# Silu into the product buffers, tanh into the norms: their room becomes a weight landing place, and the fourth band head lies over the products

**Trace summary.** One profiled execution on the slowest core, in us unless ns is written; L12 is line 12 of the kernel. 1 busy time (PEld: TensorE's weight loads), 2 busy tenths in 40 slices (PEclk: granted clock), 3 DMA queues, 4 the chain that ended last, 5 costly groups with the idle time before them and its releaser, 6 DMA issues.

```text
span 783.3 us, 8041 instructions; the slowest of 8 cores (777.1 to 783.3 us)
## 1 busy us (share of the span) xinstructions
PE 743.5 (95%) x3170; PEld 502.7 (64%) x3170; DVE 314.2 (40%) x434; ACT 259.0 (33%) x347; POOL 165.7 (21%) x80
## 2 busy tenths in 40 slices
PE   3999999999999999999999998999999999999775
PEld 2788788888888888878766644788443344633221
DVE  3753214433311333343667768987013112221101
ACT  4642223323212232234337685786000002310001
POOL 0174453554443544444000000000000000000000
PEclk9999999999999999999999999999999999999998
DMA  8993333323323231011892699999999999999993
GB/s 240 328 323 113 114 110 106 108 82 106 102 87 108 84 105 30 25 55 54 232 343 96 187 336 300 289 325 333 330 344 317 341 315 344 325 332 340 316 342 98
DMA packets 47604, 165.74 MB, mean 212 GB/s; under 512 B 6224, under 2 KB 6352, under 8 KB 47568
## 3 DMA queue, kind: packets, MB, share of 16 engines
q1 hardware_dynamic: 46320, 163.99, 65.0%
q10 hardware_dynamic: 1248, 1.25, 0.6%
HBM read 164.96 MB, written 0.26 MB: 211 GB/s over the span
## 4 chain that ended last, share of the span: by engine, by line
PE 84%; DMA 9%; DVE 4%; ACT 1%; issue 1%; SPq 1%; DVEq 0%; ACTq 0%
PE bank L1350 16%; PE bank L1352 16%; PE bank L1351 16%; PE bank L1422 7%; PE bank L1397 7%; PE bank L1409 5%; PE bank L1436 5%; DMA raw_early<-weights_dram 4%; PE bank L1466 3%; DMA h<-weights_dram 3%; PE bank L1440 2%; DMA raw_ring<-weights_dram 2%; PE bank L1514 1%; PE bank L1515 1%; PE bank L1481 1%
## 5 line engine op out<-in xcount | busy, mean ns | idle before, releaser
L1350 PE MATMUL bank<-hg_hi,w_hi 128*128 128x512 f32 x416 | 164.7, 396 | 12.7 <-DVE w_lo L436 12.7
L1352 PE MATMUL bank<-hg_hi,w_lo 128*128 128x512 f32 x416 | 162.6, 391 | 0.0
L1351 PE MATMUL bank<-hg_lo,w_hi 128*128 128x512 f32 x416 | 162.6, 391 | 0.0
L436 POOL TENSOR_TENSOR w_lo<-raw_early,w_hi 128x1024 fp32r<-128x1024 f32 x30 | 75.0, 2506 | 109.3 <-ACT w_hi L540 109.2
L1350 PEld LDWEIGHTS bank<-hg_hi,w_hi 128*128 128x128 f32 x416 | 78.6, 189 | 30.0 <-issue 13.3
L1351 PEld LDWEIGHTS bank<-hg_lo,w_hi 128*128 128x128 f32 x416 | 78.6, 189 | 17.2 <-issue 1.0
L1352 PEld LDWEIGHTS bank<-hg_hi,w_lo 128*128 128x128 f32 x416 | 78.5, 189 | 16.6
L436 POOL TENSOR_TENSOR w_lo<-raw_first,w_hi 128x1024 fp32r<-128x1024 f32 (+1 forms) x27 | 62.8, 2327 | 77.6 <-ACT w_hi L540 77.6
L898 DVE TENSOR_TENSOR tmp<-bank,norms 128x512 f32<-128x512 f32 x44 | 30.2, 691 | 118.3 <-PE bank L1352 118.2
L1350 PE MATMUL bank<-act_hi,w_hi 128*128 128x512 f32 x176 | 68.7, 390 | 1.3 <-DVE act_lo L959 1.3
L1352 PE MATMUL bank<-act_hi,w_lo 128*128 128x512 f32 x176 | 68.5, 389 | 0.0
(11 more groups left out here) (252 smaller groups left out, 962.0 us busy)
## 6 DMA issues: line engine op xcount, KB each, us to landing
raw_early<-weights_dram SPq DMA_DIRECT2D x93, 512.0 KB, 13.1
raw_act<-weights_dram SPq DMA_DIRECT2D x48, 512.0 KB, 13.7
raw_ring<-weights_dram SPq DMA_DIRECT2D x46, 512.0 KB, 15.2
raw_hg<-weights_dram SPq DMA_DIRECT2D x40, 512.0 KB, 11.1
raw_more<-weights_dram SPq DMA_DIRECT2D x30, 512.0 KB, 15.9
h<-weights_dram SPq DMA_DIRECT2D x24, 512.0 KB, 19.0
raw_first<-weights_dram SPq DMA_DIRECT2D x22, 512.0 KB, 3.8
raw_first<-weights_dram SPq DMA_DIRECT2D x8, 384.0 KB, 19.1
```

The source lines that it names most:

```text
L436: unit.tensor_tensor(lo[:, cols], raw(b)[:, cols], hi[:, cols].bitcast(F32), ALU.subtract).then_inc(done, 1)
L1350: nc.tensor.matmul(dst, hi, x_hi[:, k, :], start=(k == 0), stop=False)
L1351: nc.tensor.matmul(dst, hi, x_lo[:, k, :], start=False, stop=False)
L1352: mm = nc.tensor.matmul(dst, lo, x_hi[:, k, :], start=False, stop=(k == k_tiles - 1))
```

**Old kernel.**

- median of 3 runs: 784.16 us (784.01 to 784.17)
- profiled execution: 785.45 us
- its span on the slowest core: 783.3 us (all cores 777.1 to 783.3)
- TensorE busy: 743.5 us (95%)
- VectorE / ScalarE / GpSimd busy: 314.2 / 259.0 / 165.7 us
- chain that ended last: PE 84%, DMA 9%, DVE 4%
- HBM read: 164.96 MB

**Task.**

```python
def swiglu(x, w_gu, w_down):
    g, u = jnp.split(x @ w_gu, 2, axis=-1)
    return (jax.nn.silu(g) * u) @ w_down

# rg_lru_block: in-projection, convolution, gates r and i, then
    log_a = -LRU_C * r * jax.nn.softplus(-a_param.astype(jnp.float32))
    a = jnp.exp(log_a)
    mult = jnp.sqrt(-jnp.expm1(2.0 * log_a))
    u = mult * (i * xc.astype(jnp.float32))
    _, hseq = lax.associative_scan(combine, (a, u), axis=1)
    return (hseq.astype(h.dtype) * gate) @ w_out

# reference: DEPTH = 2, D_MODEL = 1024, D_FF = 2816, SEQ = 512
    for layer in range(DEPTH):
        h = h + 0.5 * swiglu(rmsnorm(h, ffn_norm[layer, 0]), ffn_w_gu[layer, 0], ffn_w_down[layer, 0])
        hn = rmsnorm(h, mix_norm[layer])
        if layer < N_A_LAYERS:
            h = h + rg_lru_block(hn, ...)
        else:
            h = h + swa_sink_attention(hn, k_band, v_band, ...)
        h = h + 0.5 * swiglu(rmsnorm(h, ffn_norm[layer, 1]), ffn_w_gu[layer, 1], ffn_w_down[layer, 1])
        if layer == N_A_LAYERS - 1:
            k_band, v_band, valid = shared_kv(h, kv_norm, w_kv, pos)
    return rmsnorm(h, final_norm)
```

**Change tried.** The 128x1024 buffer for silu is given up: the Silu of the second SwiGLU goes into gu, which VectorE then multiplies in place, that of the third and fourth into sq, and the turned probabilities of the attention too. Of the two tanh buffers one is left; odd tiles use the second norm buffer. What follows them moves so that raw_more has 4 places and raw_first 8, with other lifetimes. The fourth head of the first round lies over the end of the products and is made in step 3 of the projection; later fourth heads stay in po.

```diff
@@ -113,9 +113,9 @@
 VIEWS = (19376, 8192, 16384, 13096)
 
 
-RAW_PLACES = {"early": [(-1, N_BLOCKS)] * RAW_EARLY, "more": [(-1, N_BLOCKS)] * 3,
-              "first": [(-1, until) for until in (GATE[0], GATE[1], LRU0 + 2, GATE[0], GATE[1], GATE[0],
-                                                  LRU0 + 2, XB[2], LRU0 + 2)],
+RAW_PLACES = {"early": [(-1, N_BLOCKS)] * RAW_EARLY, "more": [(-1, N_BLOCKS)] * 4,
+              "first": [(-1, until) for until in (GATE[0], GATE[1], LRU0 + 2, GATE[0], GATE[1], LRU0 + 2, LRU0 + 2,
+                                                  LRU0 + 2)],
               "act": [(LRU0 - 1, N_BLOCKS)] * 8, "prefix": [(LRU0, N_BLOCKS)] * 4, "hg": [(XB[DT - 1], N_BLOCKS)] * 8} | {"slot" + str(n): [(LAST_IN_SLOT[n], N_BLOCKS)] * 2 for n in range(RING)}
 
 
@@ -232,11 +232,11 @@
             hg_lo = sb("hg_lo", [P, DT * S], F32R, where=part)
             act_hi = sb("act_hi", [P, DT * S], F32R, where=part)
             act_lo = sb("act_lo", [P, DT * S], F32R, where=part)
-            raw_more = sb("raw_more", [P, 3, BLK], where=part)
+            raw_more = sb("raw_more", [P, 4, BLK], where=part)
             lru_i = sb("lru_i", [P, 4, S], where=part)
             band_g = sb("band_g", [P, DT, BAND], where=part)
             lru_r = sb("lru_r", [P, 4, S], where=part)
-            th = sb("th", [P, 2, S], where=part)
+            th_even = sb("th_even", [P, S], where=part)
             lru_x = sb("lru_x", [P, 4, S], where=part)
             xpad = sb("xpad", [P, 2, CONV - 1 + S + 1], where=part)
 
@@ -246,15 +246,14 @@
             raw_ring = sb("raw_ring", [P, 2 * RING, BLK], where=part)
             raw_hg = sb("raw_hg", [P, 8, BLK], where=part)
             raw_act = sb("raw_act", [P, 8, BLK], where=part)
-            sb("before_first", [P, 3 * BLK], where=part)
-            raw_first = sb("raw_first", [P, 9, BLK], where=part)
+            sb("before_first", [P, 4 * BLK], where=part)
+            raw_first = sb("raw_first", [P, 8, BLK], where=part)
 
         taken[0] = overlaid
         with ExitStack() as part:
-            sb("before_products", [P, 27 * BLK], where=part)
+            sb("before_products", [P, 28 * BLK], where=part)
             products = sb("products", [P, FT * BAND], where=part)
             po = sb("po", [P, D], where=part)
-            silu_t = sb("silu_t", [P, 2, S], where=part)
             gu = sb("gu", [P, 2, S], where=part)
             sqs = sb("sqs", [P, 2, BAND], where=part)
             sqd = sb("sqd", [P, 2, 2, CHUNK], where=part)
@@ -279,7 +278,8 @@
         stat = products[:, own_end + BLK + 2 * BAND:own_end + BLK + 2 * BAND + 56].rearrange("p (a r n) -> p a r n", a=2, r=7)
         score_scale = products[:, own_end + BLK + 2 * BAND + 56:own_end + BLK + 2 * BAND + 58]
         last_rstd = sqd[:, 0, :, :]
-        prob_turned = silu_t[:, :, :].rearrange("p a (u t) -> p a u t", t=BAND)
+        prob_turned = sq[:, :, :].rearrange("p a (u t) -> p a u t", t=BAND)
+        th = (th_even[:, :], sqsum)
         q_turned = po[:, 0:DT * CHUNK].rearrange("p (k t) -> p k t", t=CHUNK)
         gained = tmp[:, :, :].rearrange("p (n a) s -> p n (a s)", n=2).rearrange("p n (k t) -> p n k t", t=BAND)
 
@@ -447,8 +447,10 @@
             return rounded(at, BLK)
 
         def band_head(b):
-            n = BAND_SPLITS.index(b) % HEAD_SLOTS
-            return band_heads[:, n, :] if n < 3 else rounded(address["po"], BLK)
+            n = BAND_SPLITS.index(b)
+            if n % HEAD_SLOTS < 3:
+                return band_heads[:, n % HEAD_SLOTS, :]
+            return rounded(address["po"] - BLK if n < HEAD_SLOTS else address["po"], BLK)
 
         def split_behind(b):
             return [n for n in SPLITS if SPLIT_BEHIND[n] == b]
@@ -600,8 +602,8 @@
 
             def first_tap(t):
 
-                if t in (0, 2):
-                    wait_left(act, 6 + t // 2)
+                if t < 4:
+                    wait_left(act, (5, 6, 6, 7)[t])
                 if t >= 4:
 
                     act.wait_ge(w_used, GATE[(t - 4) // 2] + 1)
@@ -637,7 +639,7 @@
                     act.wait_ge(lru_m2, t - 1)
                 act.wait_ge(gate_drained, 4 * (t // 2) + t % 2 + 1)
                 r = lru_r[:, t % 4, :]
-                for dst, fn, row in ((th[:, t % 2, :], ACT.Tanh, 10), (asq[t], ACT.Exp, 3), (r, ACT.Exp, 11)):
+                for dst, fn, row in ((th[t % 2], ACT.Tanh, 10), (asq[t], ACT.Exp, 3), (r, ACT.Exp, 11)):
                     if row == 3 and t in SQUARED_ON_DVE:
                         continue
                     nc.scalar.activation(dst, r, fn, bias=lc[:, row, t:t + 1],
@@ -712,12 +714,14 @@
                 n = BAND_SPLITS.index(b)
                 if n >= HEAD_SLOTS:
                     act.wait_ge(w_used, BAND_SPLITS[n - HEAD_SLOTS] + 1)
+                    act.wait_ge(proj_turned, 2)
                 elif n < 3:
                     act.wait_ge(conv_done, DT)
                     act.wait_ge(lru_gated, DT)
                     act.wait_ge(w_used, GATE[-1] + 1)
                 else:
-                    act.wait_ge(proj_turned, 2)
+                    act.wait_ge(lru_scanned, DT)
+                    act.wait_ge(gate_turned, 2)
                 act.wait_ge(raw_loaded[PLACE[b]], 16 * LOADS[b])
                 nc.scalar.activation(band_head(b), raw(b), ACT.Copy).then_inc(band_w_rounded, 1)
 
@@ -733,7 +737,7 @@
                 if i == A_END[p]:
                     act.wait_ge(w_used, first + i + 1)
                     nc.scalar.activation(po[:, 0:HALF], bank[4][:, :], ACT.Copy).then_inc(proj_copied_a, 1)
-                if p == 0 and i < 3:
+                if p == 0 and i < HEAD_SLOTS:
                     round_band_weights(BAND_SPLITS[i])
                 if i == (blocks - 5 if p == len(PROJ) - 1 else min(A_END[p] + 5, blocks - 1)):
                     if p == 0:
@@ -743,7 +747,6 @@
             def projection_end(p):
                 if p == 0:
                     round_band_x(1)
-                    round_band_weights(BAND_SPLITS[3])
                 squares(p, 1)
 
             def squares(p, half):
@@ -764,7 +767,7 @@
                     act.wait_ge(w_used, b + 1)
                     act.wait_ge(rs_ready, M_FFN[f] + 1)
                     column = rs[:, M_FFN[f]:M_FFN[f] + 1]
-                    nc.scalar.activation(silu_t[:, c % 2, 0:cols], bank[2 * (c % 2)][:, 0:cols], ACT.Silu,
+                    nc.scalar.activation(gu[:, c % 2, 0:cols], bank[2 * (c % 2)][:, 0:cols], ACT.Silu,
                                          scale=column).then_inc(g_drained, 1)
 
                 def turned_products(b):
@@ -779,7 +782,8 @@
                                                  .rearrange("p (k t) -> p k t", t=BAND), ACT.Copy
                                                  ).then_inc(products_ready, 1)
                         else:
-                            nc.scalar.activation(silu_t[:, c % 2, 0:cols // 2].rearrange("p (k t) -> p k t", t=CHUNK),
+                            act.wait_ge(own_summed, SUMS[p - 1])
+                            nc.scalar.activation(sq[:, c % 2, 0:cols // 2].rearrange("p (k t) -> p k t", t=CHUNK),
                                                  bank[6 + c % 2][:, 0:cols]
                                                  .rearrange("p (k a t) -> p k a t", a=2, t=CHUNK)[:, :, 0],
                                                  ACT.Silu).then_inc(own_silu, 1)
@@ -1018,7 +1022,7 @@
                     dve.wait_ge(lru_squared, SQUARED_ON_DVE.index(t) + 1)
                 else:
                     dve.wait_ge(lru_decay, DECAYS[t] + 2)
-                nc.vector.scalar_tensor_tensor(m2[t], asq[t], 1.0, th[:, t % 2, :], ALU.add,
+                nc.vector.scalar_tensor_tensor(m2[t], asq[t], 1.0, th[t % 2], ALU.add,
                                                ALU.mult).then_inc(lru_m2, 1)
                 dve.wait_ge(lru_decay, DECAYS[t + 1])
                 starts = lru_r[:, t % 4, :].rearrange("p (c s) -> p c s", s=CHUNK)[:, :, 0]
@@ -1054,7 +1058,7 @@
                                         .rearrange("p (k t) -> p k t", t=BAND), ALU.mult).then_inc(y_product, 1)
 
 
-            wait_left(dve, 8)
+            wait_left(dve, 7)
             nc.vector.memset(xpad[:, :, 0:CONV - 1], 0.0)
             dve.wait_ge(tables_loaded, 16)
             split_weights(XB[0])
@@ -1155,7 +1159,7 @@
                     add_half(p, 0)
                 if i == (blocks - 4 if p == len(PROJ) - 1 else A_END[p] + 6):
                     sum_squares(p, 0)
-                if p == 0 and 1 <= i < 4:
+                if p == 0 and 1 <= i <= HEAD_SLOTS:
                     rest_of_band_weights(BAND_SPLITS[i - 1])
 
             def projection_end(p):
@@ -1168,7 +1172,6 @@
                 add_half(p, 1)
                 if p == 0:
                     rest_of_band_x(1)
-                    rest_of_band_weights(BAND_SPLITS[3])
                 if A_END[p] + 6 >= blocks:
                     sum_squares(p, 0)
```

(4 more changed lines are left out.)

**After the run.** The edit hardly moved the run time (-0.35%).

The changed kernel takes 0.9965 of the time before, 95% interval 0.9955 to 0.9976: 2.7 us faster (1.9 to 3.5) of 784.12 us; its median is 781.79 us. The forecast was 1.85 us. Executions in which some cores of one die had a lower granted clock (here one of seven, 832.9 us at 0.90 to 0.94) are left out of every ratio.

A forecast was written before the change was run, and what follows sets the result against it. The prediction took the weight stream to bound the kernel from about 450 us on. It summed 784.16 - 1.55 (landing place) - 0.3 (earlier fourth head) = 782.3 us, in a range of 780.8 to 784.1.

The forecast's parts named there:

- From about 450 us on the weight stream sets the time: From about 450 us to the end: TensorE ends starved, with the 16 DMA engines full at 338 GB/s mid-phase.
- One more place is worth one block, 1.55 us: Saturated phase: one added landing place leaves 524,288 bytes less to move at 338 GB/s, 1.55 us off the end.
- It is worth that because the block lands ahead of the standstill at 415 to 434 us: Before the saturated phase: one more 512 KB block can land before the stream stands still with every place taken.
- The fourth head counts 0.3 us: Handover where TensorE idled 1.45 us: making the head inside the projection frees places sooner, put at 0.3 us.
- The low rate at 485 us: 485 to 490 us: 224 GB/s against 338, about 1.7 us lost, of which part may come back.
- Silu and tanh in other buffers cost what they did: Silu into gu and tanh into the norms: no change in cost was claimed.
- The way to the other side: Recurrence: fewer short-lived places and new waits hold up TensorE or stream; about 784.8 us, chance of slower 0.07.

**Why the direction was right and one term too small.**

The change made the kernel 2.7 us faster (ratio 0.9965, interval 0.9955 to 0.9976); 1.85 us had been forecast, 1.55 for the landing place and 0.3 for making the fourth rounded weight block (the head) sooner.

The main cause of the gain: between about 476 and 500 us, at the handover from the recurrence's output projection to the second SwiGLU, the weight stream has almost nothing queued. Each load is issued 0.02 us after TensorE has used the block 40 places back, and it lands 5 to 6 us after its issue, against 19 us at 640 to 700 us. So what starts a load sooner there brings the end forward, and the change does that twice: one more place lets each load start one block sooner, and TensorE passes the handover 1.50 us sooner. By 520 us the changed kernel had moved 1.05 MB more than the one before (84.5 against 83.4 MB, mean of 8 cores, one execution each), 3.2 us at 331 GB/s. From about 510 us the queue is long enough to keep the engines full although loads still wait for TensorE until some 605 us, and the lead is kept: at 700 us it was 1.2 MB (144.2 against 143.0).

Point by point:

- **From about 450 us on the weight stream sets the time.** Right for the end: the last 60 us of the chain of waits are three transfers of 18 to 20 us in the changed kernel as before, and the span shortened by 4.5 us while TensorE's busy time fell by 0.8 (743.5 and 742.7 us). Not right for the stretch before: up to some 605 us TensorE decides when each load starts, and at the handover the stream has no reserve to make up for it.
- **One more place is worth one block, 1.55 us.** Right in size: with the place kept and the head put back behind the projection the kernel was 1.3 us faster (0.4 to 2.3), and 0.6 MB more had landed by 470 us.
- **It is worth that because the block lands ahead of the standstill at 415 to 434 us.** The block does land there in the changed kernel, but the gain does not hang on it. With the place opened only at 451 us the bytes by 470 us were those of before (68.3 against 68.2 MB), by 520 us the lead was there (84.6 MB), and the kernel was 3.4 us faster (2.2 to 4.7). By 451 us, in spite of the standstill, all places are taken and each load waits for TensorE again; the place pays at the handover behind it. So the size came out for another reason than the one given: one block is worth one block's time there too.
- **The fourth head counts 0.3 us.** This is the step that was mis-sized. Its effect on TensorE was read rightly: the idle time before the fifth block went from 1.45 to 0.28 us and the stretch from the gates to the attention from 234.05 to 232.55 us. But it was then marked down, on the ground that TensorE has slack later. With the early head kept and the extra place used only before the recurrence's first gate block the kernel was 1.2 us faster (0.3 to 2.0), and 0.6 MB more had moved by 520 us; by the mean of the eight cores' spans it was 1.3 us, within 0.4. That excludes 0.3 us and fits the whole 1.5. The low rate at 485 us (224 GB/s, share 0.86), from which only a part was expected back, was the sign that the stream was waiting for TensorE, and there a microsecond of TensorE is worth nearly one of the end: a stop of TensorE of 6.2 us, put in at 486 us, held it up by 5.5 us and cost 5.1 us (within 1.3).
- **Silu and tanh in other buffers cost what they did.** Right as far as can be seen: with neither place nor head the ratio was 0.9995 (0.9984 to 1.0006).
- **The way to the other side**, a stream or a TensorE held up in the recurrence by new waits, did not come: the third gate block began at 443.4 us after and 443.5 before, in the mean of the cores.

The Trainium skill says in "DMA: Bandwidth & Descriptors", section "Anatomy of one DMA — SWDGE (gpsimd) path", that the DMA engines themselves never wait on a semaphore, since the wait is held on the sequencer that issues the transfer. The trace agrees for this stream, which SyncE issues: its queue waited 44 times, 52.2 us in all, for TensorE's blocks of the second SwiGLU, and issued each load only 0.02 us after the block was used.

What stays open is the split to better than some 0.5 us. The place alone (1.3) and the head alone (1.2) add up to 2.5 us against 2.7 for both, and each holds the moved buffers, measured at 0.4 us with a range of -0.5 to 1.3. Whether the place opened only at 451 us is truly better than the change (0.9956 against 0.9965) can't be said, as the intervals overlap. It is also open what keeps the queue to some twelve blocks on their way behind 605 us; no run varied it.

**What to carry to other kernels.**

A stream that looks full (share 0.85 to 1.0) can still be led by the engine that frees its buffers. Read the time from issue to landing along the run: where it falls to a few transfers' worth (here 5 to 6 us), one more buffer and each microsecond of the consumer count nearly in full; where it is long they count only as far as they outlast the queue. The same stop of 6.2 us cost 5.1 us where three blocks were queued and 2.9 us where five were (each within 1.3). A wait that the profile puts down to the consumer is real only if the buffer's use ends just before the issue: at 484 to 604 us the two were 0.02 us apart, at 730 us 28 us. Here the point that decided was the handover behind the standstill, not the standstill, and a stop of the consumer of known length, put in at the place in question, priced it directly.
